# Loading the first six chunks and their x in small steps in TensorE's order, and folding the gate branch's squares ahead of the second keys' powers

## The diff under test

The loads of x (16 tiles) are cut anew: tiles 2-3, 4-5, 6-7, 8-9 and 10-15, issued behind the weights of chunks 1 to 5, in place of tiles 2-5, 6-9 and 10-15 behind chunks 0, 2 and 4. The first three weight pairs, not the first alone, are loaded as halves of 512 KB. POOL's four small loads (one-hot table, relative bias, valid mask, share) are issued only once half of x has been split. POOL folds `y_sq` between the powers of `k0` and `k1`, not behind both, and the step `rss` (with `rbc`, two chunks behind it) comes two chunks later.

```diff
-RSS_C = Y_C + 5
+RSS_C = Y_C + 7
 RBC_C = RSS_C + 2
...
-HALVED = [("xr0", 0), ("d1", KF // KT // 2 - 1)]
-
-X_LOADS = {0: (KT, 6), 2: (6, 10), 4: (10, KD)}
+HALVED = [("xr0", 0), ("xr0", 1), ("xr0", 2), ("d1", KF // KT // 2 - 1)]
+
+X_LOADS = {1: (2, 4), 2: (4, 6), 3: (6, 8), 4: (8, 10), 5: (10, KD)}
...
             pool.memset(sel[DH:P, 1:2], 1.0).then_inc(const_ready, 1)
-            pool.dma_start(onehot[:, :], A["onehot"]).then_inc(bias_src_in, 16)
-            pool.dma_start(rel[:, :], A["rel_bias"]).then_inc(bias_src_in, 16)
-            pool.dma_start(valid[:, :], A["valid"]).then_inc(small_in, 16)
-            pool.dma_start(share[:, :], A["share"]).then_inc(small_in, 16)
             pool.wait_ge(const_ready, 2)
...
             pool.wait_ge(cols_in, 16)
+            pool.wait_ge(x_hi, KD // 2)
+            pool.dma_start(onehot[:, :], A["onehot"]).then_inc(bias_src_in, 16)
+            pool.dma_start(rel[:, :], A["rel_bias"]).then_inc(bias_src_in, 16)
+            pool.dma_start(valid[:, :], A["valid"]).then_inc(small_in, 16)
+            pool.dma_start(share[:, :], A["share"]).then_inc(small_in, 16)
             pool.wait_ge(x_lo, KD)
...
-            powers("k0", "k1")
+            powers("k0")
             pool.wait_ge(y_squared, 1)
             fold(y_sq, RT, y_sum, y_summed)
-            powers("r")
+            powers("k1", "r")
```

## The program it belongs to

```python
h = rmsnorm(x, attn_norm[l])
proj = h @ w_in[l]
q, k, v, xr, yr = jnp.split(proj, [ATTN_WIDTH, 2 * ATTN_WIDTH, 3 * ATTN_WIDTH,
                                   3 * ATTN_WIDTH + RNN_WIDTH], axis=-1)
q = rmsnorm(q.reshape(b, s, DA_HEADS, 2, DA_HEAD_DIM), da_q_norm[l])
k = rmsnorm(k.reshape(b, s, DA_HEADS, 2, DA_HEAD_DIM), da_k_norm[l])
...
o_attn = (rmsnorm(o_attn, da_subln[l]) * (1.0 - lam_init)).reshape(b, s, ATTN_WIDTH)
h_rnn = rg_lru_branch(xr, conv_w[l], conv_b[l], gate_a_w[l], gate_a_b[l], gate_x_w[l],
                      gate_x_b[l], rg_lambda[l])
o_rnn = rmsnorm(h_rnn * jax.nn.gelu(yr), rnn_out_norm[l])
x = x + jnp.concatenate([o_attn, o_rnn], axis=-1) @ w_out[l]
x = x + memory_cross_attention(rmsnorm(x, xattn_norm[l]), mem, mem_norm[l], xq_w[l], xk_w[l],
                               xv_w[l], xq_norm[l], xk_norm[l], xo_w[l])
g, u = jnp.split(rmsnorm(x, ffn_norm[l]) @ w_gate_up[l], 2, axis=-1)
x = x + (jax.nn.silu(g) * u) @ w_down[l]
```

## The kernel as it stood

| | before |
|---|---|
| median of 3 runs | 625.96 us (625.48 to 628.0) |
| profiled execution, slowest core | 626.63 us |
| its span in the trace (core 6) | 624.7 us |
| spans of the 8 cores | 617.7 to 624.7 us |
| TensorE busy, share of the span | 534.3 us, 86% |
| ACT, DVE, POOL busy | 186.1, 181.9, 57.6 us |
| chain that ended last: PE, DMA, POOL | 54%, 40%, 2% |
| moved by DMA | 198.71 MB, mean 318 GB/s |

### Profiler output for the unedited kernel

One profiled execution on the slowest core, in us unless ns is written; L12 is line 12 of the kernel. 1 busy time (PEld: TensorE's weight loads), 2 busy tenths in 40 slices (PEclk: granted clock), 3 DMA queues, 4 the chain that ended last, 5 costly groups with the idle time before them and its releaser, 6 DMA issues.

```text
span 624.7 us, 6236 instructions; the slowest of 8 cores (617.7 to 624.7 us)
## 1 busy us (share of the span) xinstructions
PE 534.3 (86%) x2462; PEld 279.3 (45%) x2462; DVE 181.9 (29%) x284; ACT 186.1 (30%) x311; POOL 57.6 (9%) x71
## 2 busy tenths in 40 slices
PE   3999999999999999999999999677676676766666
PEld 2876766667576566565634433122121221221121
DVE  2876356375742883254140000000000000000000
ACT  4925685747335772234122111000000000000000
POOL 3040030120401330013010000000000000000000
PEclk9899999999989999999999999999999999999999
DMA  8999999999767699999999999999999999999995
GB/s 244 331 315 330 331 315 340 335 330 338 247 203 244 256 313 353 333 322 338 328 327 345 343 333 330 321 345 346 337 333 338 324 338 343 338 326 338 326 338 208
DMA packets 29093, 198.71 MB, mean 318 GB/s; under 512 B 3288, under 2 KB 4184, under 8 KB 5768
## 3 DMA queue, kind: packets, MB, share of 16 engines
q1 hardware_dynamic: 27648, 195.31, 93.2%
q0 software_dynamic: 752, 2.27, 1.6%
q10 hardware_dynamic: 664, 0.73, 0.3%
HBM read 197.38 MB, written 0.92 MB: 317 GB/s over the span
## 4 chain that ended last, share of the span: by engine, by line
PE 54%; DMA 40%; POOL 2%; ACT 1%; DVE 1%; issue 1%; SPq 0%; ACTq 0%; DVEq 0%
PE acc L713 19%; DMA raw_X<-in_w_gate_up 16%; DMA raw_R<-in_w_gate_up 11%; PE acc L701 10%; PE acc L702 9%; PE acc L703 9%; DMA raw_R<-in_w_down 6%; DMA raw_X<-in_w_down 5%; DMA raw_R<-in_w_in 2%; PE acc L726 1%; PE aux L732 1%; PE aux L743 1%; PE aux L788 1%; PE aux L789 1%; POOL sq L571 1%
## 5 line engine op out<-in xcount | busy, mean ns | idle before, releaser
L713 PE MATMUL acc<-raw_R,x2T 128*64 128x512 f32 x544 | 126.2, 600 | 34.0 <-DMA raw_R<-in_w_gate_up 33.8
L701 PE MATMUL acc<-w_hi,xT 128*128 128x512 f32 x252 | 105.1, 417 | 2.0 <-DVE xT L1234 2.0
L702 PE MATMUL acc<-w_lo_R,xT 128*128 128x512 f32 x252 | 100.1, 397 | 0.0
L703 PE MATMUL acc<-w_hi,xT 128*128 128x512 f32 x252 | 99.9, 396 | 0.0
L1578 DVE TENSOR_TENSOR w_lo_R<-raw_R,w_hi 128x1024 fp32r<-128x1024 f32 x63 | 78.7, 1261 | 62.0 <-ACT w_hi L1209 61.8
L713 PEld LDWEIGHTS acc<-raw_R,x2T 128*64 128x64 f32 x544 | 36.0, 136 | 113.5 <-issue 69.7
L1552 DVE TENSOR_TENSOR hT<-gate,acc 128x256 f32<-128x256 f32 x11 | 4.6, 422 | 228.7 <-ACT gate L1183 228.7
L1209 ACT ACTIVATE w_hi<-raw_R 128x1024 fp32r<-128x1024 f32 x63 | 64.6, 1048 | 15.1 <-DMA raw_R<-in_w_in 11.9
L701 PEld LDWEIGHTS acc<-w_hi,xT 128*128 128x128 f32 x252 | 48.1, 191 | 28.9 <-issue 14.4
L1178 ACT ACTIVATE accs<-acc,rs 128x512 f32<-128x512 f32 x22 | 15.1, 687 | 147.9 <-PE acc L713 142.5
L703 PEld LDWEIGHTS acc<-w_hi,xT 128*128 128x128 f32 x252 | 48.1, 191 | 11.0
(11 more groups left out here) (209 smaller groups left out, 415.4 us busy)
## 6 DMA issues: line engine op xcount, KB each, us to landing
raw_R<-in_w_gate_up SPq DMA_DIRECT2D x64, 1024.0 KB, 33.3
raw_R<-in_w_in SPq DMA_DIRECT2D x39, 1024.0 KB, 26.9
raw_R<-in_w_out SPq DMA_DIRECT2D x16, 1024.0 KB, 10.0
raw_X<-in_w_gate_up SPq DMA_DIRECT2D x16, 1024.0 KB, 33.6
raw_R<-in_w_down SPq DMA_DIRECT2D x16, 1024.0 KB, 33.8
raw_W<-in_w_gate_up SPq DMA_DIRECT2D x8, 1024.0 KB, 32.6
raw_R<-in_xk_w SPq DMA_DIRECT2D x4, 1024.0 KB, 5.8
raw_R<-in_xv_w SPq DMA_DIRECT2D x4, 1024.0 KB, 13.4
```

Source lines behind the costliest of these rows:

```text
L701: pe.matmul(to, x_h, hi[:, k, :], start=first, stop=False)
L702: pe.matmul(to, x_h, lo[:, k, :], start=False, stop=False)
L703: mm = pe.matmul(to, x_l, hi[:, k, :], start=False, stop=last)
L713: mm = pe.matmul(bank(g)[k * T:(k + 1) * T, :], stationary(g, tiles[n]), raw_of(c)[:, k, :], start=i == 0, stop=n >= len(tiles) - KT)
```

## Forecast, written ahead of the run

TensorE was taken to bound the kernel, its early gains moving the weight stream and end. Terms 1.2 to 2.0 + 1.5 + 1.3 + 3.3 sum to 7.3 to 8.1 us, weighed to 6.5: 619.5 us, range 616.5 to 624.0.

## Measured

Run time stayed within half a per cent, down by 0.28%.

The changed kernel takes 624.93 us (median of 20 runs), the kernel before beside it 626.64 us: ratio 0.9972, 95% interval 0.9959 to 0.9986. It is faster by 1.7 us, where 6.5 us were forecast. In some executions of any kernel one die is slowed as a whole; ratios and mean spans here leave those out, medians do not.

The account below looks back on a forecast made before the run.

Parts of the forecast that it names:

- What sets the end: After about 360 us the weight loads wait for slots TensorE frees, so time TensorE gains early moves stream and end.
- Chunk 1 earlier: At the start, less x ahead of chunk 1's weights shortens TensorE's 1.97 us wait; gain 1.2 to 2.0 us.
- The first fall of the clock: Behind the wait for chunk 1 the clock falls to 0.50 for 3 us; another 1.5 us if it goes.
- The wait on y_sum: Gate branch: TensorE's 1.34 us wait for POOL's folded squares goes when the fold comes first; counted as 1.3 us.
- the second keys' powers now end later: Gate branch on POOL: these powers end some 1.5 us later, costing nothing, as the vector engine took them up only at 166.92 us.
- The second fall of the clock: Behind the y_sum wait TensorE runs 7 us at a clock of 0.52; 3.3 us gained, counted as likely gone.
- The way to the other side: x behind its weights: scalar engine starves TensorE at chunks 2 to 6, clock falls anew, 628 us; slower given 0.04.

## Afterwards

### Why the prediction was wrong

**The main cause of the measured outcome.** The change has two parts, and only one of them brings time to the end. Folding the gate branch's squares first takes TensorE's wait of 1.34 us away on every core; alone it measured 0.9969 (0.9932 to 1.0006) of the time of the kernel before, and 2.0 us less on cores 0 to 5, give or take 0.8 (cores 6 and 7 had a lower clock on the chips of these runs and are left out). The new loads alone measured 0.9985 (0.997 to 1.0), with 0.6 us more on the same six cores, give or take 0.8. They bring chunk 1 of the first weight group earlier and then starve TensorE at chunks 4 to 6, because the stream is slower and less even with the weights of chunks 2 to 5 cut, each pair of 1 MB into two loads of 512 KB. With these weights loaded whole and everything else of the change kept, the kernel took 627.64 us beside 631.48 us of the kernel before, 0.9937 (0.991 to 0.9965), and the last part of chunk 6's weights landed at 24.0 us on the mean of the cores, against 27.5 us in the changed kernel. The cut alone, made in the kernel before, moved that landing from 25.2 to 27.7 us. There it cost nothing that was seen (616.6 against 616.8 us on cores 0 to 3): TensorE's waits came to 3.3 us in both, 1.9 us of them before chunk 1 instead of all, so what the late landing took back is what chunk 1 had gained.

**What sets the end: right.** The prediction held that TensorE's early time moves the weight stream and the end with it. Where the fold first took 1.4 us out of TensorE's work around it, cores 0 to 5 ended 2.0 us sooner; where the start gained another 2.8 us (the first step behind the first weight group came at 40.4 us, not 43.2), they ended 5.1 us sooner in all.

**Chunk 1 earlier, 1.2 to 2.0 us: it came, and the step behind it failed.** Chunk 1's weights were taken up 2.2 us sooner (9.4 us on the mean, 11.6 before), and TensorE's wait before it, 1.97 us on core 6, became 0.36 us on the slowest core of the changed kernel. On the mean of the cores it went from 3.3 to 0.6 us, more than forecast, since core 6 had the shortest wait of the eight. The prediction counted this as a gain without following the stream on to chunk 6. It took the rate ahead of chunk 1 (311 to 367 GB/s on core 6, in windows of 2 us from 10 to 16 us) to hold for any cut of the loads. With the halved weights DMA moved 300 GB/s from 12 to 24 us, against 337 before, and the 16 parts of chunk 6's load landed 4.3 us apart, against 2.3. The first part landed at 23.2 us, against 22.9; the last at 27.5, against 25.2. A chunk waits for the last part. TensorE's waits from 12 to 60 us came to 4.2 us on the mean of the cores, 3.3 before. One of the new waits, before chunk 5, was for that chunk's x and not its weights (the scalar engine stood 1.82 us for it on core 5); with the weight pairs whole and the same pieces of x it did not stand for x there (core 2).

The Trainium skill, page "DMA: Bandwidth & Descriptors", section "Why a DMA increments its semaphore by 16 and not by 1", says that the engines of one load finish independently and that only the full count means that all has landed. By that section the parts may spread and the consumer waits for the last, and the traces agree: the parts of chunk 6's load spread over 4.1 to 5.0 us with the halves and over 2.0 to 2.5 us without, and the scalar engine took the chunk up within 0.1 us of the last one.

The same page of the Trainium skill, section "Measured (HBM→SBUF, 128 partitions, SWDGE, issued from GpSimd)", advises loads of 1 MiB or more, from figures of one core loading alone. If that rule carries over to these loads, halving loads of 1 MB costs rate, and this case agrees in direction: 300 to 321 GB/s with halves, 337 to 344 without. The 256 KB pieces of x, in place of pieces of 512 KB, left the rate at 341 GB/s here, so the rule's direction holds for the weights and not for every small piece, and the measurement decides.

**The first fall of the clock, 1.5 us if it goes: it moved.** At 16 to 19 us the clock was 0.50 on core 6 before and is now 1.00; behind the new waits it is 0.57 at 32 to 36 us on core 5. The price, too, was read from core 6 alone: from 12 to 24 us its clock was 0.86, that of the other seven cores 0.72, so before the change they lost about twice as much to this fall. Windows of the kernel before, on core 6 and then on core 2 (columns: stretch, us, busy time of TensorE, its weight loads, vector, scalar engine and POOL, granted clock, DMA share, GB/s):

```profile
12.00:24.00 12.00, 10.03 (x36) 7.75 (x36) 8.62 (x13) 11.16 (x21) 0.00 (x0) 0.86 0.99 337
```

```profile
12.00:24.00 12.00, 8.67 (x27) 6.57 (x26) 8.60 (x13) 11.17 (x21) 0.00 (x0) 0.72 1.00 335
```

Over the first 60 us the mean clock of the cores rose from 0.94 to 0.98, and still the first weight group ended no sooner: 44.4 us in the changed kernel and 43.2 us with its loads alone, against 43.2 us before. That these two differ by 1.2 us with the same start shows how far single executions lie apart.

**The wait on y_sum, 1.3 us: right.** The wait for the folded squares is gone. From the first score product to the first product of `v` and `aT`, TensorE needs 35.7 us, against 37.1 us on seven of the eight cores before: 1.4 us, the wait itself. That the second keys' powers now end later cost nothing, as forecast: nothing of the gain was taken back in this stretch.

**The second fall of the clock, 3.3 us: the term that did not exist.** It was read from core 6, the slowest core of one execution, and taken as the price of the wait. All 8 cores of the kernel before have the same wait of 1.3 us, and the clock fell behind it on core 6 alone: in the window from 166 to 178 us it was 0.72 there and 1.00 on the other seven. In the two other kernels with the old order on POOL, the new loads alone and the halved weights alone, the wait was there on all eight cores and the clock stayed at 1.00 from 150 to 200 us: one fall behind 24 such waits. This term alone is half of the 6.5 us forecast. The core that ends last in a trace is more likely than the others to have had such a thing happen to it; without that fall another core would have ended the launch hardly sooner (core 1 at 623.7 us, core 6 at 624.7 us).

**The way to the other side.** The forecast of a slower kernel, 628 us, named starving at chunks 2 to 6. It came at chunks 4 to 6, and not from the scalar engine's pace: in the changed kernel that engine stood idle before the weights of chunks 4, 5 and 6 (1.42, 1.30 and 1.87 us on core 5), so it was not the limit: the landings were. And this cancelled the gain of the start instead of outweighing the whole.

**What stays open.** Why a load of 512 KB that takes 4 KB of each 8 KB row lands less evenly was not taken apart: its shorter rows, its stride in the source and the larger number of loads change together. Short rows by themselves do not explain it: from 12 to 24 us in the changed kernel (mean of 8 cores, worked out from the packet records of the trace) a 4 KB row of the halved weights took 234 ns, 17.5 bytes per ns, but a 2 KB row of x took 96 ns, 21.3 bytes per ns, as fast as the whole 8 KB weight rows of the kernel before (391 ns, 21.0). What the halves cost at the end in the new order was measured only as a difference to the kernel before on one chip, not beside the changed kernel. A loss of up to 1 us from the small loads' late place is also open.

### What to carry to other kernels

When a chain of loads is re-cut so that its first consumer starts sooner, follow it to the point where the bytes loaded are the same again, and read when the last of the 16 parts lands there; cutting large loads can win the first chunk and lose the sixth. Take a cost from the slowest core of a trace only after the same window on the other cores has shown it, above all a fall of the clock. And judge the two parts of a change apart: here the one with the plain 1.3 us wait carried the result, and the other was worth nothing until two entries were taken out of its list of halved loads.

### What the runs showed of the hardware

- Loads of 512 KB (4 KB per partition) in place of 1 MB (8 KB per partition) for four chunks, with all 8 cores loading, lowered the rate from 337 to 311 GB/s between 12 and 24 us and doubled the spread of the parts of a following whole load, from 2.3 to 5.0 us. Pieces of 256 KB among whole loads did neither (341 GB/s, 2.0 us).
- A wait of 1.3 us of TensorE that was the same on all 8 cores was followed by a fall of the granted clock (to 0.52 for 7 us) on one of them, and by none on the 16 cores of two more traces with the same wait.
- The same kernel took 626.64, 631.48 and 627.32 us beside these kernels on the chips it was given; on the latter two, cores 6 and 7 ran at a clock of 0.95 and ended 8 to 10 us after the others.
